# Rotating queries and keys of a neighbourhood attention by transfers within SBUF instead of matmuls

## The diff under test

The rotation matrix leaves the constants, and the sine table carries the sign instead. For each pair ScalarE issues eight transfers of 16 partitions within SBUF, behind its copy of the values in the unit that makes the pair; they write the pair with its halves exchanged into the buffer RS. GpSimd's cosine product waits for the transfers, since it overwrites their source. VectorE's sine product reads RS instead of PSUM and stands right before the addition. TensorE has no part in the rotation, and its waits for the shared PSUM bank go; the last pair is treated as the others, its VectorE work at turn 6 of the attention loop.

```diff
@@ -83,8 +83,8 @@
-C1 = {"ident": 0, "rot": 128, "cos": 256, "sin": 512, "colmask": 768, "fold": 832}
-NC1 = 840
+C1 = {"ident": 0, "cos": 128, "sin": 384, "colmask": 640, "fold": 704}
+NC1 = 712
@@ -104,7 +104,6 @@
 def first_constants():
     out = np.zeros((P, NC1), np.float32)
     out[:, 0:128] = np.eye(P)
-    out[:, C1["rot"]:C1["rot"] + P] = rotation(HD // 4, HD // 2)
     t = np.arange(SEQ)
     inv = 10000.0 ** (-np.arange(HD // 4) / (HD // 4))
     for p in range(P):
@@ -112,7 +111,7 @@
         pos = (t // GRID_W) if d < HD // 2 else (t % GRID_W)
         ang = pos * inv[d % (HD // 4)]
         out[p, C1["cos"]:C1["cos"] + SEQ] = np.cos(ang)
-        out[p, C1["sin"]:C1["sin"] + SEQ] = np.sin(ang)
+        out[p, C1["sin"]:C1["sin"] + SEQ] = np.sin(ang) * (1.0 if p % (HD // 2) >= HD // 4 else -1.0)
     for p in range(P):
         start = min(max(p % GRID_W - 8, 0), GRID_W - 16)
         row = np.full(GRID_W, NEG, np.float32)
@@ -595,7 +594,7 @@
                      "sub", "lam", "t0", "t1", "t2", "t3")
             return small[:, bass.ds(names.index(name + "_" * c) * KT + n, w)]

-        turns_done, pairs_done = [0], [0]
+        turns_done = [0]
         SUM_BANK, VAR_BANK, COL_BANK, ROW_BANK = 4, 5, 5, 6

         def bank(p, j, n=1):
@@ -653,7 +652,7 @@

         s_nvt = sem("na_values_transposed")
         s_nvc = sem("na_values_copied")
-        s_nrot = sem("na_rotated")
+        s_nswap = [sem(f"na_halves_swapped{x}") for x in range(2)]
         s_nrc = sem("na_rope_cosine_parts")
         s_nr1 = sem("na_sin_part")
         s_nr2 = sem("na_roped")
@@ -1521,18 +1520,20 @@

             return (NK if i < 4 else NQ)[:, 2 * (i % 4):2 * (i % 4) + 2, 0:SEQ]

-        def na_rope_pe(pe, i):
+        def na_swap(act, i):

             q, k = (next(s for s in steps if s["name"] == x)["U0"] for x in "qk")
-            pe.wait_ge(s_free, (k if i < 4 else q) + i % 4 + 3)
-            pe.wait_ge(s_mod, turns_done[0])
-            if i:
-                pe.wait_ge(s_nr1, i)
-            for x in range(2):
-                last = nc.tensor.matmul(PS[:, COL_BANK, x * SEQ:(x + 1) * SEQ], con1[:, C1["rot"]:C1["rot"] + P],
-                                        na_tiles(i)[:, x, :], start=True, stop=True)
-            last.then_inc(s_nrot, 1)
-            pairs_done[0] = i + 1
+            act.wait_ge(s_free, (k if i < 4 else q) + i % 4 + 3)
+            if i > 1:
+                act.wait_ge(s_nr2, i - 1)
+            half = HD // 4
+            for p in range(0, P, half):
+                o = p ^ half
+                nc.scalar.dma_start(RS[p:p + half, i % 2, :].rearrange("p (a t) -> p a t", a=2),
+                                    na_tiles(i)[o:o + half]).then_inc(s_nswap[i % 2], 16)
+
+        def na_swapped(i):
+            return 128 * (i // 2 + 1)

         def na_values_pe(pe, h):

@@ -1552,19 +1553,12 @@
             act.wait_ge(s_nvt, h + 1)
             nc.scalar.copy(NV[:, n, a * PW:(a + 1) * PW], PS[:, SUM_BANK, :]).then_inc(s_nvc, 1)

-        def na_sin_dve(dve, i):
+        def na_rope_dve(dve, i):

             sin = bc(con1[:, C1["sin"]:C1["sin"] + SEQ], 2)
-            rot = RS[:, i % 2, :].rearrange("p (a t) -> p a t", a=2)
-            dve.wait_ge(s_nrot, i + 1)
-            nc.vector.tensor_tensor(rot, PS[:, COL_BANK, :].rearrange("p (a t) -> p a t", a=2), sin,
-                                    ALU.mult).then_inc(s_nr1, 1)
-
-        def na_rope_dve(dve, i):
-
             x, rot = na_tiles(i), RS[:, i % 2, :].rearrange("p (a t) -> p a t", a=2)
-            if i < KT - 1:
-                na_sin_dve(dve, i)
+            dve.wait_ge(s_nswap[i % 2], na_swapped(i))
+            nc.vector.tensor_tensor(rot, rot, sin, ALU.mult).then_inc(s_nr1, 1)
             dve.wait_ge(s_nr1, i + 1)
             dve.wait_ge(s_nrc, i + 1)
             nc.vector.tensor_tensor(x, x, rot, ALU.add).then_inc(s_nr2, 1)
@@ -1588,8 +1582,6 @@
                 if j == 1:
                     pe.wait_ge(s_nvc, KT)
                     pe.wait_ge(s_mod, turns_done[0])
-                    na_rope_pe(pe, KT - 1)
-                    pe.wait_ge(s_nr1, KT)
                 if j < NU // 2:
                     hp, qt = j // 2, j % 2
                     if j % 4 == 0:
@@ -1659,8 +1651,6 @@
         def na_dve(dve, link):

             for t in range(NU + 9):
-                if t == 0:
-                    na_sin_dve(dve, KT - 1)
                 if t == 6:
                     na_rope_dve(dve, KT - 1)
                 if t == 8:
@@ -1706,7 +1696,7 @@
         def na_pool(pool):
             cos = bc(con1[:, C1["cos"]:C1["cos"] + SEQ], 2)
             for i in range(KT):
-                pool.wait_ge(s_nrot, i + 1)
+                pool.wait_ge(s_nswap[i % 2], na_swapped(i))
                 nc.gpsimd.tensor_tensor(na_tiles(i), na_tiles(i), cos, ALU.mult).then_inc(s_nrc, 1)
             for u in range(0, NU, 2):
                 pool.wait_ge(s_nr, u + 1)
@@ -1915,8 +1905,6 @@
                     pe.wait_ge(s_mod, t)
                 else:
                     pe.wait_ge(s_mod0, 1)
-                if pairs_done[0]:
-                    pe.wait_ge(s_nr1, pairs_done[0])
                 turns_done[0] = t + 1
                 ada_fold().then_inc(s_adacols, 1)

@@ -2068,8 +2056,6 @@
                                 ada_part(ADA_FIRST + A // 4, A % 4)
                         if isinstance(S, int) and S + c in sum_after:
                             ada_sum(sum_after[S + c])
-                        if not rolled(s) and c == 0 and u in s.get("pairs", ()):
-                            na_rope_pe(pe, s["pairs"][u])
                         if not rolled(s) and (u, c) in s.get("levels", ()):
                             level_pe(pe, s["layer"], *s["levels"][u, c])
                         if not rolled(s) and c == 1 and u in s.get("halves", ()):
@@ -2332,6 +2318,7 @@
                         y_high(s, 0)
                     if "halves" in s:
                         na_values_act(act, s["halves"][u])
+                        na_swap(act, s["halves"][u])

                 behind(act, s, split_high, epilogue, second, between,
                        after if "at" in s or "halves" in s or name == "branch" else None)
```

## The computation

```python
def _rotate(x, cos, sin):
    x1, x2 = jnp.split(x, 2, axis=-1)
    return jnp.concatenate([x1 * cos - x2 * sin, x2 * cos + x1 * sin], axis=-1)

def apply_axial_rope(x, tables):          # x: (B, S, 16 heads, 64)
    cos_r, sin_r, cos_c, sin_c = tables
    half = HEAD_DIM // 2                  # 32: first half by grid row, second by grid column
    return jnp.concatenate([_rotate(x[..., :half], cos_r, sin_r),
                            _rotate(x[..., half:], cos_c, sin_c)], axis=-1)

    qkv = (hx @ w_qkv).reshape(B, S, 3, N_HEADS, HEAD_DIM)
    q = apply_axial_rope(qkv[:, :, 0], rope)
    k = apply_axial_rope(qkv[:, :, 1], rope)
    v = qkv[:, :, 2]
    ...
    s_win = jnp.einsum('bjqhd,bjkhd->bhjqk', q_r, k_blk) * scale
```

## Where the time went without the edit

| | before |
|---|---|
| median of 3 runs | 2824.25 us (2819.57 to 2826.85) |
| the profiled execution | 2822.39 us, its span 2820.0 us, granted clock 0.998 |
| TensorE busy over the span | 2757.6 us (98%) |
| keys, 508 to 551 us (43.00 us) | TensorE 43.00, VectorE 38.75, ScalarE 10.43, GpSimd 5.18 us busy |
| queries, 551 to 574 us (23.00 us) | TensorE 22.08, VectorE 16.31, ScalarE 7.75, GpSimd 4.49 us busy |
| attention loop, 574 to 640 us (66.00 us) | TensorE 62.99, VectorE 50.48, ScalarE 44.91, GpSimd 27.82 us busy |

### One profiled run, no edit

The page is one execution under the profiler, slowest core; times in us unless marked ns, Lnnn a source line. Parts: engine busy times, 40 slices in busy tenths (PEclk is TensorE's granted clock), DMA queues, the critical chain, the costliest instruction groups (busy, mean ns, idle before and its releaser), DMA issues. The chain is left out here.

```text
span 2820.0 us, 52990 instructions
## 1 busy us (share of the span) xinstructions
PE 2757.6 (98%) x20282; PEld 2474.5 (88%) x20282; DVE 1838.2 (65%) x2826; ACT 1318.1 (47%) x1934; POOL 347.5 (12%) x306
## 2 busy tenths in 40 slices
PE   8999999999999999999999999999999999999998
PEld 4678886868888889888999999799999999989998
DVE  4257676877657657766656655668756565676884
ACT  2222213265546535564454443556644435446663
POOL 2111011141110110111101001101101010020110
PEclk9999999999999999999999999999999999999999
DMA  9776665515675675465535435255555453534564
GB/s 333 247 240 209 233 204 150 179 38 150 193 232 157 187 238 160 145 195 185 157 122 173 138 120 158 76 157 164 169 176 156 142 155 95 183 102 134 166 183 131
DMA packets 586170, 474.44 MB, mean 168 GB/s; under 512 B 28720, under 2 KB 547888, under 8 KB 585664
## 3 DMA queue, kind: packets, MB, share of 16 engines
q1 hardware_dynamic: 584464, 460.44, 53.1%
q0 software_dynamic: 1520, 11.39, 1.3%
HBM read 470.66 MB, written 4.72 MB: 169 GB/s over the span
## 5 line engine op out<-in xcount | busy, mean ns | idle before, releaser
L2399 DVE TENSOR_TENSOR low<-raw,high 128x1024 fp32r<-128x1024 f32 (+1 forms) x744 | 909.4, 1225 | 573.9 <-ACT high L2166 570.2
L2166 ACT CAST high<-raw 128x1024 fp32r<-128x1024 f32 (+1 forms) x744 | 769.7, 1037 | 823.0 <-PE PS L2064 681.5
L2062 PE MATMUL PS<-NHh,high 128*128 128x272 f32 (+1 forms) x2112 | 614.7, 291 | 7.0 <-DVE low L2399 5.0
L2064 PE MATMUL PS<-NHh,low 128*128 128x272 f32 (+1 forms) x2112 | 605.8, 287 | 0.0
L2063 PE MATMUL PS<-NHl,high 128*128 128x272 f32 (+1 forms) x2112 | 604.9, 286 | 0.0
L2062 PEld LDWEIGHTS PS<-NHh,high 128*128 128x128 f32 x2112 | 397.1, 188 | 10.1 <-DVE low L2399 5.8
L2063 PEld LDWEIGHTS PS<-NHl,high 128*128 128x128 f32 x2112 | 397.7, 188 | 0.6
L2064 PEld LDWEIGHTS PS<-NHh,low 128*128 128x128 f32 x2112 | 397.4, 188 | 0.0
L2060 PE MATMUL PS<-XX,high 128*128 128x512 f32 x966 | 346.6, 398 | 0.0
L2062 PE MATMUL PS<-XX,high 128*128 128x512 f32 (+1 forms) x752 | 269.1, 358 | 2.8 <-DVE XX L2486 2.3
L2059 PE MATMUL PS<-XX,low 128*128 128x256 f32 x966 | 271.5, 281 | 0.0
(11 more groups left out here) (355 smaller groups left out, 5025.8 us busy)
## 6 DMA issues: line engine op xcount, KB each, us to landing
raw<-w_in_dram SPq DMA_DIRECT2D x416, 256.0 KB, 3.1
raw<-ffn_w_in_dram SPq DMA_DIRECT2D x352, 256.0 KB, 3.4
part<-ada_w_dram SPq DMA_DIRECT2D x256, 256.0 KB, 4.7
raw<-w_ffn_in_dram SPq DMA_DIRECT2D x176, 256.0 KB, 3.2
raw<-ffn_w_out_dram SPq DMA_DIRECT2D x160, 256.0 KB, 3.1
raw<-w_branch_dram SPq DMA_DIRECT2D x96, 256.0 KB, 3.0
raw<-w_ffn_out_dram SPq DMA_DIRECT2D x80, 256.0 KB, 3.0
raw<-na_w_qkv_dram SPq DMA_DIRECT2D x48, 256.0 KB, 3.1
```

The costliest lines, as they stand in the source:

```text
L2062: nc.tensor.matmul(out, wh, xh, start=begin, stop=False)
L2064: last = nc.tensor.matmul(out, wl, xh, start=False, stop=end)
L2166: nc.scalar.copy(high[:, slot, 0:nk, :], raw[:, slot, 0:nk, :]).then_inc(s_high, 1)
L2399: nc.vector.tensor_tensor(low[:, slot, 0:nk, :], raw[:, slot, 0:nk, :], high[:, slot, 0:nk, :].bitcast(F32), ALU.subtract).then_inc(s_low, 1)
```

## A guess before measuring

TensorE was taken as the bound in keys and queries; 6.0 us for seven rotations plus 1.9 us for the eighth, minus 1 us given back, made 6.9 us, a little less for lost overlap: 2817.5 us, 8 in 10 between 2810 and 2826.

## On the chip

The kernel now needs 0.75% more time.

| | before | with the change |
|---|---|---|
| median | 2823.47 us (2819.57 to 2826.85, 4 runs) | 2845.98 us (2843.93 to 2849.05, 4 runs) |
| ratio | | 1.0075, 95% interval 1.0062 to 1.0088 |
| span of the profiled execution | 2820.0 us | 2846.1 us |
| TensorE busy | 2757.6 us (98%) | 2763.6 us (97%) |

What follows compares the result with a forecast made beforehand.

Steps and rivals of the forecast that it cites:

- The bound: Key and query projections, 508 to 574 us: TensorE bounds, busy all 43 us of keys, 22.08 of 23 us of queries.
- The gain: Keys and queries: seven rotations taken off TensorE, each holding it for 0.86 us, together 6.0 us.
- The start of attention: Eighth rotation removed there: 1.10 us of matmuls and 0.78 us of waiting, about 1.9 us; about 1 us given back.
- the 1 us given back: Start of the softmax: last pair's cosine product on GpSimd comes before its first normalisation, costing about 1 us.
- the 1.9 us: Start of attention: eighth rotation's 1.10 us of matmuls plus TensorE's 0.78 us wait for VectorE saved.
- The step that failed: Each pair's swap: eight issues on idle ScalarE; eviction, issue, 3.1 us landing, 1.29 us cosine, addition barely fit 7.06 us.
- The way named for a slower end: Keys, queries, attention start: swap well over 3.1 us stalls VectorE before evictions; about +10 us, 2834 us; slower: chance 0.11.

## Looking back

### Why the prediction was wrong

**The main cause.** Each pair is moved by eight transfers, and ScalarE needs 0.61 us to issue each, 5.0 us a pair, in which it does nothing else that stands behind them. In the queries these 5.0 us stood between a unit's eviction and the next high split of weights, and closed a round of eviction, issues, high split, low split, rotation, next eviction: 10.47 us for a query unit that took 7.05 us. Two numbers show it. With one transfer of the same 256 KB a pair, the halves copied instead of exchanged, the kernel took 2818.76 us against 2822.74 us before. With all eight issues kept, and VectorE's rotation one unit later, moving the high split ahead of the issues took the kernel from 2843.20 us (20.5 us over the kernel before on the same chip) to 2824.91 us (0.1 us under it, on another chip).

Point by point:

- *The bound.* The prediction took TensorE as the bound in keys and queries. That was right for the kernel before (43.00 us busy of 43.00, and 22.08 of 23.00), and it stopped being so: TensorE was busy for 18.77 of 23.00 us in the same window of the changed kernel.
- *The gain.* Seven rotations on TensorE were put at 0.86 us each, 6.0 us together. With one issue a pair, keys and queries were shorter by 4.89 us in the trace, about 0.70 us a rotation. The mechanism is right, the size a little high.
- *The start of attention.* The prediction took 1.9 us for the last rotation and its wait, and gave back 1 us for GpSimd's cosine product. With one issue a pair the stretch became longer by 1.31 us instead of shorter by 0.9. The first exponential came 0.91 us sooner after the last query eviction (2.46 us for 3.37), not 1.9; GpSimd's cosine product, now ahead of its first normalisation, took that back and 0.14 us more (normalisation at 4.63 us for 4.49). So the 1 us given back was right, and the 1.9 us were mis-sized: even before, the transposes had waited for GpSimd (1.09 us). Another 1.02 us came behind the first transposes, which ran at a granted clock of 0.52 (1.94 us for 1.06) after TensorE had waited 2.38 and 2.28 us with 1.13 us of scores between; no term of the sum stood for that.
- *The step that failed.* "Each swap is eight issues on ScalarE, which idles there": the issues were given no time. ScalarE was idle there, for 15 of 23 us in the queries, but in pieces of 1.8 to 2.8 us, in which it waited for TensorE between two splits with a due date. The 7.06 us of a query unit were said to hold "eviction, issue, 3.1, 1.29 and VectorE's addition", barely; with 0.68 us for the eviction and 0.69 for the addition that leaves 1.3 us for the issue of all eight, and they took 5.0. The profile before had a number for it: SyncE's issues of weight pieces took 0.37 to 0.47 us each at the median, so eight of them could have been put at 3 us or more. The sum did not use it.
- *The way named for a slower end* was a swap that lands well after 3.1 us, with VectorE stopped ahead of each eviction, 2834 us. It acted on the first pair of keys, whose last issue ended at 514.36 us and whose products could start at 520.28: VectorE waited 2.27 us there ahead of an eviction (and 0.37 us at the third pair). Elsewhere VectorE was stopped, but not by that: the transfers landed 2.4 to 2.6 us after their issue at the median, and with the rotation moved a unit later, so that no query eviction waits for a fresh transfer, the kernel stayed at 2843.20 us and its query units at 10.4 us. The kernel did become slower, as this way forecast, but in the main for another reason.

Where the 22.85 us of the profiled executions lie: 7.15 in the keys, 10.21 in the queries, 5.49 from the last query eviction to the norm. The queries are the closed round, three units at 3.4 us. In the last part the eight issues of the last pair stand ahead of the first exponential (596.66 us, right behind issues from 591.62 to 596.62) and ahead of the landing at 598.08 us, for which GpSimd's cosine product and behind it the first normalisation wait. The second ends later: with the issues on SyncE the exponential was not held up, and the first transposes still came 10.52 us after the last query eviction, against 10.31 in the change and 6.21 before. With the issues added to the kernel before, where GpSimd waits for no transfer, it was 8.60 us. This is the place where the prediction gave back 1 us. With only the high splits moved, this part kept its 5.46 us. The keys are mixed: their units have more room (9.0 to 12.3 us before), and 4.70 of the 7.15 us lie in the first, in which VectorE waited 2.44 us for the high split behind the issues and 2.27 us for the transfers; 2.45 us lie in the last. With the rotation a unit later 5.3 us of the 7.15 went in the trace, but the runs of that kernel were not faster than those of the change by more than the noise (1.0078 of before, 1.0061 to 1.0095, for 1.0075).

Taking ScalarE out was not enough either: with the issues on SyncE the kernel took 2836.81 us. There eviction, 4.9 us of issues, landing, cosine product and addition made a round of 9.63 us. And with the issues alone added to the kernel before, for copies that no other engine uses, it took 2835.88 us. On either engine, and with or without a wait for the data, the 5 us of issues lengthened the round in which they stood. With the rotation a unit later and the high split ahead of the issues they stood in no such round, and the query units were 6.5 to 7.8 us long with all eight issues in them.

The granted clock fell too, to 0.80 in 551 to 574 us and 0.63 in 574 to 600 us of the changed kernel, where it had been 1.00, after TensorE had become idle for want of split weights. In the queries it is a consequence: the round of 10.47 us has no piece of TensorE in it. At the start of attention it cost time: four score matmuls took 2.08 us instead of 1.13 there, at a granted clock of 0.50, the lower level of 1.2 GHz. The 1.39 us lost behind the first transposes are an estimate of what it cost from there on; no run had the clock alone changed, so that share is argued and not shown.

The Trainium skill, page "DMA: Bandwidth & Descriptors", section "Issuing engines are not separate DMA queues", says that the sequencer's time to initiate a DMA is usually small relative to the DMA itself. For one transfer the traces do not contradict it: 0.61 us for an issue against 2.4 us from issue to landing, a quarter. For a pair it does not hold: eight issues one behind another took 5.0 us, twice a landing, and the measurement decides. Its page "Perfetto Trace Analysis", section "DMA Instruction — HWDGE (DVE, Sync)", says that the recorded span of such an instruction ends when the sequencer is free again, and holds none of the data's movement. The traces agree: the split behind the issues began 0.09 us after the last one's record, and the same record of about half a microsecond stood for 32 KB and for 256 KB.

What stays open: whether the eight issues can be hidden wholly, the last pair's included, so that the 4.9 us won on TensorE are kept. That was not tried, and neither was the high split ahead of the issues with the rotation left in its place.

### What to carry to other kernels

A transfer costs its issuing engine a fixed piece of its own time (0.5 to 0.6 us here, for 32 KB as for 256 KB), so multiply it by the number of issues before calling a move of data free. An engine that is idle for two thirds of a stretch can still be the wrong place for 5 us in one block: look at what stands behind the block in its order, and who waits for that. When a unit gets longer by a constant, write down the closed round from one eviction to the next with the start times of both engines; if its pieces add up to the unit's length, the cure to try is to take one of them out of the order or to make it shorter (one issue a pair, and the high split moved ahead, did so here).

### What the runs showed of the hardware

- The time of an issue hardly depended on size: 0.61 us for 16 partitions and 32 KB, 0.48 to 0.60 us for 128 partitions and 256 KB, on ScalarE; eight small ones took 5.0 us on ScalarE and 4.9 us on SyncE.
- ScalarE could run a split while its next transfers were being issued (a cast from 555.29 for 1.05 us, issues from 555.44), but work that stood behind the issues waited for all of them.
- VectorE's and GpSimd's products from SBUF, 128x512 float32 each, did not overlap freely, though they write different tiles. VectorE's took 1.75 to 1.82 us when it started while GpSimd's ran, and 0.69 us otherwise. GpSimd's took 2.05 to 2.08 us when it started while VectorE's low split ran, and 1.30 us when it started just ahead of VectorE's sine product (520.28 and 520.31 us), which then took 1.82. The excess is about what was left of the product that had started first. In the kernel before the same showed as a low split of 2.15 us instead of 1.23 beside GpSimd's 1.29.
- Times from issue to landing of 32 KB transfers within SBUF spread from 1.9 to 6.5 us in one execution, with a median of 2.5 us.
